# A two-layer decoder in split float32: the subtraction of the weights' low parts moved by one unit in VectorE's program

### What does this kernel compute?

```python
for l in range(2):
    h = rms_norm(x, mix_norm[l]);  z = h @ w_in[l]            # 1024 -> 6816
    c_q, c_kv, k_r, hq, hf, hi, hg, guv, gates = split_sizes(z, IN_SIZES)
    y_a = mla(c_q, c_kv, k_r, ...) @ w_branch_a[l]            # 8 heads, softmax over 512 keys
    y_b = hgrn2(hq, hf, hi, hg, ...) @ w_branch_b[l]          # 4 heads, chunks of 64
    y_c = gmlp(guv, ...) @ w_branch_c[l]
    g_a, g_b, g_c = jnp.split(jax.nn.sigmoid(gates), 3, axis=-1)
    x = x + (g_a * y_a + g_b * y_b + g_c * y_c) @ w_mix_out[l]
    x = x + cross_attn(rms_norm(x, ...), rms_norm(mem, ...), ...)   # 4 heads
    gt, up = jnp.split(rms_norm(x, ...) @ ffn_w_in[l], 2, axis=-1)  # 2 x 2816
    x = x + (jax.nn.silu(gt) * up) @ ffn_w_out[l]
return rms_norm(x, final_norm)
```

### What was edited?

VectorE subtracts the low part for unit n+4 not right behind its eviction of unit n, but at the beginning of its next unit, ahead of the eviction of n+1. Where two units stand side by side in the list, the order of instructions is what it was. Where steps stand between them, VectorE does the steps first and the subtraction afterwards. Nothing else is touched.

```diff
@@ VectorE's program
                     elif kind == "u":
                         name, j = step[1:]
                         b = bank(*step)
+
+                        for q in freed(UNIT_AT[(name, j)] - 1) if UNIT_AT[(name, j)] else []:
+                            weight_low(l, q)
                         if name in ("gv", "gu"):
                             dve.wait_ge(*after(l, *step))
...
-                    if kind == "u":
-                        for q in freed(UNIT_AT[step[1:]]):
-                            weight_low(l, q)
             ends("vector")
```

### What does the profiler show before the change?

One profiled execution on the slowest core, in us unless ns is written; L12 is line 12 of the kernel. 1 busy time (PEld: TensorE's weight loads), 2 busy tenths in 40 slices (PEclk: granted clock), 3 DMA queues, 4 the chain that ended last, 5 costly groups with the idle time before them and its releaser, 6 DMA issues.

```text
span 2274.6 us, 31655 instructions
## 1 busy us (share of the span) xinstructions
PE 2206.3 (97%) x10429; PEld 1791.3 (79%) x10429; DVE 1352.5 (59%) x2101; ACT 1001.4 (44%) x1455; POOL 9.2 (0%) x12
## 2 busy tenths in 40 slices
PE   6999999999999999999989999999999999999998
PEld 5787786667888888888868887766688888888886
DVE  7867777665565544443378677866665555444432
ACT  5655644444344423232355565444444443323222
POOL 1000000000000000000000000000000000000000
PEclk9999999999999999999999999999999999999999
DMA  5222221233333233333342222122343323333331
GB/s 162 75 66 66 66 58 48 57 78 112 109 118 102 82 100 97 100 91 96 86 114 75 66 65 59 41 61 58 96 116 104 115 88 97 98 93 102 93 95 63
DMA packets 368094, 197.09 MB, mean 87 GB/s; under 512 B 24268, under 2 KB 361528, under 8 KB 367928
## 3 DMA queue, kind: packets, MB, share of 16 engines
q1 hardware_dynamic: 362008, 185.68, 29.3%
q10 hardware_dynamic: 5920, 9.31, 1.3%
HBM read 191.68 MB, written 2.10 MB: 85 GB/s over the span
## 4 chain that ended last, share of the span: by engine, by line
PE 81%; DVE 10%; issue 4%; ACT 3%; DMA 1%; ACTq 0%; DVEq 0%; SPq 0%
PE PS L565 23%; PE PS L567 23%; PE PS L566 23%; PE PS L784 2%; DVE wL L1330 2%; PE PS L807 2%; PE PS L725 1%; DVE attn L1513 1%; DVE mprod L1509 1%; PE PS L794 1%; PE PS L624 1%; PE PS L622 1%; PE PS L623 1%; DVE rstd L1533 1%; ACT wH L928 1%
## 5 line engine op out<-in xcount | busy, mean ns | idle before, releaser
L928 ACT ACTIVATE wH<-raw 128x1024 fp32r<-128x1024 f32 (+4 forms) x406 | 383.6, 946 | 1004.1 <-PE PS L567 900.5
L565 PE MATMUL PS<-hH,wH 128*128 128x512 f32 x1696 | 675.6, 398 | 18.2 <-DVE wL L1330 14.6
L566 PE MATMUL PS<-hL,wH 128*128 128x512 f32 x1696 | 663.0, 391 | 0.0
L567 PE MATMUL PS<-hH,wL 128*128 128x512 f32 x1696 | 663.0, 391 | 0.0
L1330 DVE TENSOR_TENSOR wL<-raw,wH 128x1024 fp32r<-128x1024 f32 (+4 forms) x406 | 436.9, 1077 | 174.9 <-ACT wH L928 172.4
L565 PEld LDWEIGHTS PS<-hH,wH 128*128 128x128 f32 x1696 | 320.1, 189 | 90.8 <-issue 17.2
L566 PEld LDWEIGHTS PS<-hL,wH 128*128 128x128 f32 x1696 | 320.2, 189 | 68.0 <-issue 3.2
L567 PEld LDWEIGHTS PS<-hH,wL 128*128 128x128 f32 x1696 | 319.6, 188 | 68.3
L1293 DVE TENSOR_TENSOR gate<-PS,rh 128x512 f32<-128x512 f32 x92 | 63.6, 691 | 151.3 <-PE PS L567 150.3
L567 PE MATMUL PS<-fH,wL 128*128 128x512 f32 x352 | 136.9, 389 | 0.0
L565 PE MATMUL PS<-fH,wH 128*128 128x512 f32 x352 | 136.9, 389 | 0.0
(11 more groups left out here) (340 smaller groups left out, 3252.3 us busy)
## 6 DMA issues: line engine op xcount, KB each, us to landing
raw<-in_w_in SPq DMA_DIRECT2D x106, 512.0 KB, 3.9
raw<-in_ffn_w_in SPq DMA_DIRECT2D x88, 512.0 KB, 3.8
raw<-in_xa_w_kv SPq DMA_DIRECT2D x32, 512.0 KB, 4.0
raw<-in_ffn_w_out SPq DMA_DIRECT2D x32, 512.0 KB, 4.0
raw<-in_w_mix_out SPq DMA_DIRECT2D x16, 512.0 KB, 4.3
raw<-in_xa_w_q SPq DMA_DIRECT2D x16, 512.0 KB, 4.0
raw<-in_xa_w_o SPq DMA_DIRECT2D x16, 512.0 KB, 4.1
raw<-in_ffn_w_out SPq DMA_DIRECT2D x16, 384.0 KB, 3.3
```

The lines of the kernel that those rows point to most:

```text
L565: nc.tensor.matmul(o, w0, xh(k0 + k), start=(first and k == 0), stop=False)
L566: nc.tensor.matmul(o, w0, xl(k0 + k), start=False, stop=False)
L567: ins = nc.tensor.matmul(o, w1, xh(k0 + k), start=False, stop=(last and k == kts - 1))
L928: nc.scalar.activation(wH[:, PLACE[n] % NS, 0:w], raw[:, PLACE[n] % NR, 0:w], ACT.Copy).then_inc(*did("scalar", "hi", n))
```

### How long did it take before?

| | |
|---|---|
| time, median of 3 | 2273.79 us (2273.67 to 2275.33) |
| profiled execution, its time and its span | 2276.36 us, 2274.6 us |
| TensorE busy | 2206.3 us (97%) |
| VectorE busy | 1352.5 us (59%) |
| ScalarE busy | 1001.4 us (44%) |
| weights' low parts on VectorE (wL) | 406 instructions, 436.9 us |
| idle of VectorE just before them | 174.9 us, of it 172.4 us until ScalarE's high part |
| TensorE 128x512 matmuls of L565, L566, L567 on hH and hL | 3 x 1696, 391 to 398 ns each |
| chain that ended last | TensorE 81%, VectorE 10%, issue 4%, ScalarE 3% |

### What happened to the run time?

Slower: a run takes 0.64% more time than it did.

The changed kernel takes 2289.23 us (median of 4 runs, 2285.91 to 2291.86) against 2274.56 us before (4 runs, 2273.67 to 2275.35): 14.7 us more, ratio 1.0064 with a 95% interval of 1.0046 to 1.0082. It is slower, where 2263.5 us had been forecast. The profiled execution of the changed kernel has a span of 2284.1 us, that of the kernel before 2274.6 us.

A forecast was written before the change was run, and what follows sets the result against it. TensorE, busy 97% of the span, was taken as the bound; some 16 us of its 20.9 us of waits on VectorE steps would go, a third come back, leaving about 10.5 us gain: 2263.5 us, range 2255 to 2273 us.

The forecast's parts named there:

- TensorE bounds the kernel: Whole kernel: TensorE is busy 97% of the span with untouched work, so only its 68 us not busy can change.
- VectorE's steps between units get done up to 1.2 us sooner: Ahead of the state update: a 1.22 us low-part subtraction goes behind the step; VectorE's busy time stays.
- TensorE's waits on four of them (20.9 us): Recurrence and gMLP statistics: 19 waits for VectorE steps, 20.9 us together, of which some 16 us go.
- the log of the forget gate: TensorE's five waits of 5.7 us on this step: about 4.5 us were to go.
- the short waits on the state update: Six short TensorE waits of 3.0 us on the state update: were to go whole.
- The long waits on the state update: Six TensorE waits of 8.2 us, longest 1.8: about 6 us were to go.
- those on the column sum: Two TensorE waits of 4.0 us in the gMLP statistics: 1.2 us each, 2.4 us, were to go.
- its 1.22 us subtraction: The low part VectorE subtracts ahead of the state update; moved behind it, the step is done up to 1.2 us sooner.
- a third of the 16 us: Share of the gain expected back as waits for ScalarE or TensorE's own order, leaving about 10.5 us.
- later subtractions cause no new wait: Attention head: low part moves from 410.94 to about 417 us; needed three units on, so no new wait of weight.
- late raw buffers holding up ScalarE: Most of 16 heads: ScalarE stands at the next load ahead of its probability copies, some 2 us uncovered; slower chance 0.06.
- the 2285 us forecast for it: End time if late raw buffers hold up ScalarE and eat the gain; slower by over 0.2% had chance 0.06.

### Why was the prediction wrong?

The main cause: 70 subtractions per layer moved behind steps in VectorE's program; many of them had filled gaps in which VectorE waits anyway, and they came to stand in front of evictions for which a chain waits. The change costs 14.7 us (2274.56 to 2289.23 us); with these and 9 more subtractions per layer cut to 8 columns in both orders, and the rest of the program kept, the same move costs 7.4 us (2245.27 to 2252.68 us), and TensorE's waits grow by 2.5 us with it, not by 10.4 us. So VectorE's time in these places makes about half of the lost time and three quarters of the added waits. The halves are rough, with four runs of each kernel that spread over up to 7.5 us, and with a base that is itself some 28 us faster.

- That TensorE bounds the kernel and that its work stays was right: busy 2206.3 us before, 2204.7 us after.
- That VectorE's steps between units get done up to 1.2 us sooner, and that TensorE's waits on four of them (20.9 us) would shrink by some 16 us, failed, and this is the step that the forecast fell with. The part that held is the log of the forget gate (5.7 to 1.4 us) and the short waits on the state update (3.0 us to none), 7.3 us. The long waits on the state update grew from 8.2 to 12.6 us and those on the column sum from 4.0 to 5.2 us. I had read the gain off the first state update of a head, for which TensorE waits only 0.5 us, and took its 1.22 us subtraction for that of every update. At the four updates for which TensorE waits longest, 0.68 us of subtraction left from behind the eviction and 1.22 us, that of the unit before, came ahead of it, and these waits grew from 1.8 to 2.7 us each. With the move in the gMLP and the recurrence alone the kernel took 2275.70 us against 2274.4 us, ratio 0.9997 to 1.0016: the gain and the loss cancel. That a third of the 16 us would come back as other waits was a guess with no row behind it; all of it came back.
- That later subtractions cause no new wait was right only for the weights themselves: TensorE's wait for low parts at the start of a layer is 14.6 us before and 15.1 us after. The prediction asked who needs the low part, and not who needs VectorE at the moment at which it is now made. In an attention head the subtraction moved from the wait for the scores to between the normalised probabilities and the evictions, and the query came 1.13 us later. With the 16 subtractions around the softmax of the latent attention moved alone the kernel took 2278.04 us, 3.6 us more, and the waits at the scores grew from 5.3 to 8.9 us.
- The way to a slower kernel that the prediction named, late raw buffers holding up ScalarE, exists at another place and is the smaller part. ScalarE's copies of the probabilities did not cause it (4.1 us of wait before and after); in the cross-attention ScalarE waited 3.0 us for a weight load, and TensorE's wait on the values' low part grew from 4.2 to 6.8 us. With VectorE in the order of before and only the loads that late or later, the kernel took 2279.73 us, 5.3 us more. That this is an upper bound is argued, from loads that are no earlier than in the changed kernel, and not shown. A slower kernel had been given 6 chances in 100; that the 2285 us forecast for it lies near the measured 2289.23 us is luck, as the way there was mostly another.

The parts do not add up exactly: 5.3 us (late loads), 3.6 us (softmax) and 1.3 us (gMLP and recurrence, within noise) are 10.2 of 14.7 us, and the first overlaps the others. The cross-attention's own steps and the interplay of moved and unmoved subtractions were not run alone. The change without the two attentions' softmax and the pairwise attention of the recurrence still cost 5.0 us, while its waits of TensorE sum to 62.5 us, against 62.0 us before. What makes those 5.0 us, and how the rest splits, stays open.

The page "Trainium Architecture — The Big Picture" of the Trainium skill (section "Inside one NeuronCore") says that every engine has its own instruction stream and meets the others only at semaphores. The traces agree: what VectorE has next in its stream decides what its waiting is worth, and with the same instructions on every engine one order took 14.7 us longer.

### What carries over to other kernels?

In this kernel background work in an engine's stream was free only while it stood where the engine would wait anyway; before moving such work, look up the idle time just ahead of each step that it passes, and what stands behind the place to which it goes. When a series of such instructions moves by one place, a step loses one and gains the one before it, so count both, with their sizes. And if a wait shrinks from 172.4 to 137.9 us on an engine that is idle 41% of the time, look where the 34.5 us went before taking them for a gain.

### What did the runs show of the hardware?

A short wait of TensorE can be followed by a lower clock. In the changed kernel TensorE waited 1.39 us for the query at 431.04 us, and soon after ran mostly at the 1.2 GHz level for some 3.5 us; in the windows of that kernel (busy us and counts by engine, then the granted clock, the DMA share and GB/s):

```profile
427.30:431.00 3.70, 2.35 (x9) 1.00 (x8) 2.11 (x4) 1.59 (x2) 0.00 (x0) 1.00 0.35 92
...
432.50:436.00 3.50, 3.50 (x10) 1.89 (x8) 1.51 (x4) 1.46 (x4) 0.00 (x0) 0.57 0.01 2
```

TensorE was busy 2.35 of 3.70 us, and from 432.5 us had a mean clock of 0.57 for 3.5 us: a pair of 96x512 score matmuls there took 1.75 us where the same pair took 1.07 us in the kernel before. The page "TensorE: Matmul & The Clock Gate" of the Trainium skill has the clock fall back to 1.2 GHz when a kernel's waits interrupt the matmuls (section "HAM oscillation — how this bites in real kernels"); the trace agrees at this place in that the fall comes behind a wait. The waits for loads in the page's example last some 3 to 5 us, and here one of 1.39 us was enough. It does not always come so: behind the wait of 1.81 us at 276.97 us in the kernel before the granted clock stayed at 1.00 until 290 us, and behind one of 2.68 us at 1403.49 us in the changed kernel until 1415 us.

Between before and after the clock explains nothing that the runs can tell: the mean granted clock is 0.988 in both. It goes with the spread of one kernel's times: of the changed one, the run at a clock of 0.990 took 2285.91 us and the one at 0.986 took 2291.66 us. The profiled execution of the changed kernel is the one of 2285.91 us, its fastest, and that of the kernel before took 2276.36 us, 1.8 us above the median; so the two spans differ by 9.5 us and the medians by 14.7 us.
